# The edges of a two-block transformer on one TensorE-bound core: start, pooling mixer, second-stream means, conditioning products and output turned differently

## What was changed

- Start: the first weight unit is loaded in one unit's space as four DMAs of a quarter each, and split in quarters, interleaved with the input; the input is transposed two chunks to a bank, and its high and low parts are made straight from PSUM, two chunks at a time. The fp32 copies of the later chunks and the second unit's low part come afterwards.
- Pooling mixer: the low part of a group's mixed channels is written after the next weight unit's low part; the group products of the last two chunks go ahead of the last input window; the product's output is scaled straight from PSUM by both engines, with no fp32 copy.
- Second stream: its mean is taken in the second of the two products that start the next stage (in the MLA mixer in the product before), near its beginning, and its variance comes behind the splits.
- Conditioning: `period` is 4 in place of 5 in the first block, 2 as before in the next two feed-forwards, and 1 from the feed-forward ahead of the MLA mixer on.
- End: unscaled chunks, multiplied by the gain alone, are turned and squared-and-summed per token on TensorE (a one-column matmul) as they come; the root is of two columns; the scale is applied on the way out of PSUM, one half by ScalarE and one by VectorE, and stored with two DMAs.

```diff
@@ class Pe
-        self.period = 5
+        self.period = 4
@@ product
-                        self.second_mean if self.norming else midway)
+                        midway)
@@ start_products
-                            [() for _ in keys], midway=self.second_mean if self.norming else None, at=3)
+                            [() for _ in keys],
+                            midway=self.second_mean if self.norming and len(units) == len(takes) else None, at=1)
@@ transpose_in
-            ps = self.bank(name, d)
-            self.transpose(ps[:, 0:P], tok[:, 0, d * P:(d + 1) * P])
-            self.transpose(ps[:, P:2 * P], tok[:, 1, d * P:(d + 1) * P], ("full", (name, d)))
+            ps, t0 = self.bank(name, d) if d % 2 == 0 else ps, d % 2 * S
+            self.transpose(ps[:, t0:t0 + P], tok[:, 0, d * P:(d + 1) * P])
+            self.transpose(ps[:, t0 + P:t0 + S], tok[:, 1, d * P:(d + 1) * P],
+                           *([("full", (name, d - 1))] if d % 2 else ()))
+
+    def first_unit(self, view, x, keys):
+        self.taken = 1
+        if not self.k.marks.wet:
+            self.k.plan.append(([(512 * r, view[:, 2 * r:2 * r + 2, :]) for r in range(4)], UNIT, 0, None))
+        hi, lo = (self.m[n][0][:, :].rearrange("p (a b) -> p a b", a=DC) for n in ("hi", "lo"))
+        def chunk(c):
+            self.q.wait_ge(*self.at("lo_piece", c // 2))
+            return x(c)
+        self.product(0, hi, lo, DC, chunk, S, keys)
@@ ffn
-                    elif f1 == last and d0 == DC - 2 and out_norm:
-                        self.mean(out_norm, 0, self.m["tmp"][:, 0:S])
+                    elif out_norm == "rF" and d0 == DC - 2 and f0 == first:
+                        self.turn_out(range(DC // 2))
@@ pool_mixer
+        for g in (3, 2, 1):
+            window(g)
+        groups, group_hi, group_lo = self.take(a["pool_w_group"][0].rearrange("g (c p) e -> p (g c) e", p=P))
+        group(7)
+        group(6)
+        window(0)
+        for e in (5, 4, 3, 2, 1, 0):
+            group(e)
@@ mla_mixer
-        self.project(("mla_q2",), w_in[:, 256:384], 128, xq, S)
+        unit, hi, lo = self.take(w_in[:, 256:384].rearrange("(k p) n -> p k n", p=P))
+        self.product(unit, hi, lo, DC, xq, S, [("mla_q2", 0)], midway=self.second_mean)
+    def turn_out(self, chunks):
+        for half in {d // 4 for d in chunks}:
+            for t in range(2):
+                if half == 0:
+                    self.bank("squares_out", t)
+                self.bank("out", t, half)
+        for d in chunks:
+            self.q.wait_ge(*self.at("scaled", d))
+            for t in range(2):
+                self.transpose(self.k.ps("out", t, d // 4)[:, d % 4 * P:(d % 4 + 1) * P],
+                               self.k.tmp_chunks()[:, d, S + t * P:S + (t + 1) * P], ...)
+            self.q.wait_ge(*self.at("x_square", "rF", d, 0))
+            for t in range(2):
+                self.mm(self.k.ps("squares_out", t)[:, 0:1], self.k.tmp_chunks()[:, d, t * P:(t + 1) * P],
+                        self.m["mean_w"][:, 0:1], d == 0, d == DC - 1, ...)
@@ program, on TensorE and VectorE
+        self.period = 1
         self.ffn(6, "rC", None, "rD")
@@ class Act, norm_start
-        self.rms_chunks(name, layer, shift, 0, (5, 6))
+        self.rms_chunks(name, layer, shift, 0, (5, 6, 7))
         self.root(name, 1, S)
-        self.rms_chunks(name, layer, shift, 0, (7,))
@@ setup
+        self.first_high(0)
+        self.first_high(2)
+        self.first_piece(0)
+        self.first_high(4)
+        self.first_piece(1)
+        self.first_high(6)
+        self.first_piece(2)
+        self.first_piece(3)
@@ finish
-        self.root("rF", 0, 0)
-        for d in range(DC):
...
+        self.root("rF", 0, 0, 2)
+        for half in range(2):
+            self.q.wait_ge(*self.at("full", ("out", 0, half)))
+            self.q.e.activation(self.k.rows()[:, 0, half * 512:half * 512 + 512], self.k.ps("out", 0, half)[:, :],
+                                ACT.Copy, scale=self.m["stat"][:, 1, 0:1]).then_inc(...)
@@ class Dve, norm_start
-        self.rms_chunks(name, name, layer, shift, 0, (5, 6))
-        self.variance(name, 1, ("mean", name, 1), 1.0, RMS_EPS, S)
-        self.rms_chunks(name, name, layer, shift, 0, (7,))
+        self.rms_chunks(name, name, layer, shift, 0, (5, 6, 7))
         for _ in range(self.late):
             self.take()
         self.take(SPLIT_SLOTS - 1)
+        self.variance(name, 1, ("mean", name, 1), 1.0, RMS_EPS, S)
         self.newton(name, 1, S)
@@ pool_mixer
+        for g in (3, 2, 1):
+            self.take()
+            if g < 3:
+                low(g + 1)
+            window(g)
+        self.take()
+        pooled(7)
+        pooled(6)
+        self.take(SPLIT_SLOTS - 1)
+        low(1)
+        window(0)
+        pooled(5)
+        low(0)
+        for e in (4, 3, 2, 1, 0):
+            pooled(e)
@@ finish
-        for d in range(DC):
-            x = self.m["x"][:, d, 0:S]
-            self.q.wait_ge(*self.at("root", "rF", 0))
-            self.q.e.scalar_tensor_tensor(x, x, self.k.gain("final_g_2", d), y, ALU.mult, ALU.mult).then_inc(
-                *self.mark("final", ("scaled", d)))
+        for half in range(2):
+            self.q.wait_ge(*self.at("full", ("out", 1, half)))
+            self.q.e.tensor_scalar(self.k.rows()[:, 1, half * 512:half * 512 + 512], self.k.ps("out", 1, half)[:, :],
+                                   y[:, 1:2], None, ALU.mult).then_inc(...)
@@ class Sp
+        for t in range(2):
+            for half in range(2):
+                self.q.wait_ge(*self.at("row_half", t, half))
+            self.q.e.dma_start(out[:, t, :], self.k.rows()[:, t, :]).then_inc(...)
```

More of the change, by code:

```diff
@@ L146, in ps, with rows @@
         return self.m["banks"][self.use[key]]
+    def rows(self):
+        return self.m["work"][:, 0:2048].rearrange("p (t n) -> p t n", t=2)
     def tok(self):
@@ L392, in ffn @@
                 if i == 0 and f0 == 0:
-                    self.product(*self.take(gate[:, :, 0:2 * P]), DC, x, n, [("gate", 0, 0), ("gate", 0, 1)])
+                    self.first_unit(gate[:, :, 0:2 * P], x, [("gate", 0, 0), ("gate", 0, 1)])
                     self.columns()
@@ L515, in pool_mixer, with window, group @@
         h_hi, h_lo = self.k.h_views(S)
-        self.project(("pool_in",), a["pool_w_in"][0], D, self.inputs(epoch, 0, S), S, backwards=True)
-        unit, hi, lo = self.take(a["pool_w_group"][0].rearrange("g (c p) e -> p (g c) e", p=P))
-        for e in reversed(range(DC)):
+        view = a["pool_w_in"][0].rearrange("(k p) n -> p k n", p=P)
+        x = self.inputs(epoch, 0, S)
+        def window(g):
+            unit, hi, lo = self.take(view[:, :, 2 * g * P:(2 * g + 2) * P])
+            self.product(unit, hi, lo, DC, x, S, [("pool_in", 2 * g), ("pool_in", 2 * g + 1)])
+        def group(e):
             g, j = e // 2, (e % 2) * P
@@ L968, in setup, with first_high, first_piece @@
     def setup(self):
-        self.transpose_in("x0", 0)
+        self.first_high(0)
[6 more added lines that the diff above has]
+        self.first_piece(3)
+        self.split = self.place = 1
+        self.transpose_in("x0", 0)
+    def first_high(self, d):
+        self.q.wait_ge(*self.at("full", ("x", d)))
+        self.q.e.activation(self.m["in_hi"][:, d:d + 2, 0:S],
+                            self.k.ps("x", d)[:, :].rearrange("p (d t) -> p d t", d=2), ACT.Copy).then_inc(
+            *self.mark("in_hi", ("in_hi", "x0", d, 0)))
+    def first_piece(self, r):
+        raw, hi = (self.m[n][0][:, 512 * r:512 * r + 512] for n in ("raw", "hi"))
+        self.q.wait_ge(*self.at("raw_part", 0, 512 * r))
+        self.q.e.activation(hi, raw, ACT.Copy).then_inc(*self.mark("hi_split", ("hi_piece", r), ("hi", 0)))
     def transpose_in(self, name, s):
@@ L1123, in keep, with high, pooled @@
                 *self.mark("pool_u", ("free", ("pool_in", d))))
[L1124 to L1132, removed]
-        self.in_free = [("full", ("pool_in", 1))]
[L1134 to L1144, removed]
+            if d % 2 and d < DC - 1:
+                high(d // 2 + 1)
+        def high(g):
+            stat = self.m["stat"][:, g % 2, :].rearrange("p (d t) -> p d t", d=2)
+            self.q.wait_ge(*self.at("mixed32", g))
+            self.free(self.h_free)
+            self.q.e.activation(h_hi[:, 2 * g:2 * g + 2, :], stat, ACT.Copy).then_inc(
+                *self.mark("mixed_hi", ("mixed_hi", g)))
+        def pooled(e):
+            self.q.wait_ge(*self.at("full", ("pool_y", e)))
+            self.q.e.activation(h_hi[:, DC + e, :], self.k.ps("pool_y", e)[:, 0:S], ACT.Copy,
+                                scale=self.k.gain("pool_scale", e)).then_inc(*self.mark("pool_hi", ("pool_hi", e)))
+        for g in (3, 2, 1):
+            self.take()
+            keep(2 * g)
+            keep(2 * g + 1)
+        self.take()
+        pooled(7)
+        pooled(6)
+        self.take(SPLIT_SLOTS - 1)
+        keep(0)
+        keep(1)
```

(100 more changed lines are left out.)

42 lines of the change are left out of this document (21 added, 21 removed).

## The computation

```python
def _pool_mixer(x, w_in, w_group, scale, w_out):
    u = (x @ w_in).reshape(B, S, 4, 256)
    ...                               # centred window means over 2, 4, 8, 16 tokens
    mixed = mean - u
    y = jnp.einsum('bsgc,gce->bsge', mixed, w_group).reshape(B, S, D_MODEL) * scale
    return y @ w_out

def rmsnorm(x, g):
    return x * lax.rsqrt(jnp.mean(x * x, axis=-1, keepdims=True) + EPS) * g

def half_ffn(x, shift, scale, gate, g, w_gate, w_up, w_down):
    h = rmsnorm(x, g) * (1 + scale) + shift
    return x + 0.5 * gate * swiglu(h, w_gate, w_up, w_down)

def second_block(x, c, ctx, ...):
    for layer in range(DEPTH):        # DEPTH = 2
        mod_l = silu(c) @ ada_w[layer] + ada_b[layer]        # 9 vectors of 1024
        mod_c = silu(c_ctx) @ ada_w[layer] + ada_b[layer]
        x_l, x_c = half_ffn(x_l, ...), half_ffn(x_c, ...)    # 256 tokens each, D_MODEL = 1024, D_FF = 2816
        ...                           # mixer: Fourier + neighbourhood attention, then latent attention (MLA)
        x_l = half_ffn(x_l, ...)      # and x_c, but in the last layer
    return rmsnorm(x_l, final_g)
```

## Where the time went without the edit

| what | value |
|---|---|
| time, median of 3 runs (range) | 2969.41 us (2966.87 to 2969.79) |
| profiled execution: its own time, its span | 2967.14 us, 2965.1 us |
| TensorE matmul busy | 2833.6 us, 96% |
| VectorE, ScalarE busy | 1766.3 us (60%), 1122.9 us (38%) |
| DMA, mean over the span | 149 GB/s |
| mean granted TensorE clock | 0.983 |
| chain that ended last | TensorE 79%, VectorE 6%, ScalarE 3% |

### One profiled run, no edit

One profiled execution on the slowest core, in us unless ns is written; L12 is line 12 of the kernel. 1 busy time (PEld: TensorE's weight loads), 2 busy tenths in 40 slices (PEclk: granted clock), 3 DMA queues, 4 the chain that ended last, 5 costly groups with the idle time before them and its releaser, 6 DMA issues.

```text
span 2965.1 us, 44287 instructions
## 1 busy us (share of the span) xinstructions
PE 2833.6 (96%) x19076; PEld 2587.4 (87%) x19076; DVE 1766.3 (60%) x2405; ACT 1122.9 (38%) x1506; POOL 71.6 (2%) x52
## 2 busy tenths in 40 slices
PE   8997999999999899899999999999999999989898
PEld 7997999998999799888888868888888888877898
DVE  5767767766455677665555455555556555565754
ACT  4435544444455544332223353321223222255443
POOL 0000000000021100000000030000000000000000
PEclk9999999999999899999999999999999999999999
DMA  7663555666544266443433401444334353332552
GB/s 259 210 214 117 182 199 188 199 231 207 171 149 146 76 217 203 148 162 119 146 131 110 128 29 58 142 135 150 127 103 154 115 167 120 100 110 72 182 181 93
DMA packets 409352, 440.95 MB, mean 149 GB/s; under 512 B 20354, under 2 KB 369990, under 8 KB 409030
## 3 DMA queue, kind: packets, MB, share of 16 engines
q1 hardware_dynamic: 409014, 437.67, 44.9%
q10 hardware_dynamic: 144, 0.46, 0.1%
HBM read 433.11 MB, written 4.98 MB: 148 GB/s over the span
## 4 chain that ended last, share of the span: by engine, by line
PE 79%; DVE 6%; ACT 3%; issue 1%; POOL 0%; DVEq 0%; ACTq 0%
PE bank L262 78%; DVE lo L1445 1%; PE bank L273 1%; ACT hi L873 1%; ACT in_hi L932 0%; DVE ada_acc L1467 0%; DVE in_lo L1572 0%; DVE tmp L1561 0%; DVE tmp L1792 0%; DVE tmp L1814 0%; DVE tmp L1600 0%; DVE x L1666 0%; ACT tmp L942 0%; DVE soft L1925 0%; DVE stat L1548 0%
## 5 line engine op out<-in xcount | busy, mean ns | idle before, releaser
L262 PE MATMUL bank<-in_hi,hi 128*128 128x256 f32 (+1 forms) x3760 | 1196.1, 318 | 51.2 <-DVE in_lo L1844 19.0
L262 PE MATMUL bank<-in_lo,hi 128*128 128x256 f32 (+1 forms) x3760 | 1185.3, 315 | 0.0
L262 PE MATMUL bank<-in_hi,lo 128*128 128x256 f32 (+1 forms) x3760 | 1184.9, 315 | 0.0
L1445 DVE TENSOR_TENSOR lo<-raw,hi 128x2048 fp32r<-128x2048 f32 (+4 forms) x357 | 767.7, 2156 | 447.1 <-ACT hi L873 446.9
L873 ACT ACTIVATE hi<-raw 128x2048 fp32r<-128x2048 f32 (+4 forms) x357 | 641.5, 1801 | 614.9 <-PE bank L262 598.8
L262 PEld LDWEIGHTS bank<-in_hi,hi 128*128 128x128 f32 x3760 | 725.4, 193 | 105.7 <-issue 37.7
L262 PEld LDWEIGHTS bank<-in_lo,hi 128*128 128x128 f32 x3760 | 725.8, 193 | 41.6
L262 PEld LDWEIGHTS bank<-in_hi,lo 128*128 128x128 f32 x3760 | 725.3, 193 | 42.2
L262 PE MATMUL bank<-h_hi,hi 128*128 128x256 f32 (+1 forms) x1608 | 503.8, 313 | 9.8 <-DVE h_lo L1894 5.1
L262 PE MATMUL bank<-h_hi,lo 128*128 128x256 f32 (+1 forms) x1608 | 500.3, 311 | 0.0
L262 PE MATMUL bank<-h_lo,hi 128*128 128x256 f32 (+1 forms) x1608 | 500.1, 311 | 0.0
(11 more groups left out here) (154 smaller groups left out, 1830.1 us busy)
## 6 DMA issues: line engine op xcount, KB each, us to landing
raw<-in_ffn_w_gate SPq DMA_DIRECT2D x88, 1024.0 KB, 5.4
raw<-in_ffn_w_up SPq DMA_DIRECT2D x88, 1024.0 KB, 5.3
raw<-in_ada_w SPq DMA_DIRECT2D x72, 1024.0 KB, 5.0
raw<-in_ffn_w_down SPq DMA_DIRECT2D x64, 1024.0 KB, 4.9
raw<-in_attn_w_qkv SPq DMA_DIRECT2D x36, 1024.0 KB, 5.0
raw<-in_ffn_w_down SPq DMA_DIRECT2D x20, 768.0 KB, 4.5
raw<-in_ab_w_in SPq DMA_DIRECT2D x8, 1024.0 KB, 5.7
raw<-in_ffn_w_down SPq DMA_DIRECT2D x15, 512.0 KB, 3.5
```

The lines of the kernel that those rows point to most:

```text
L262: done = self.q.e.matmul(out, lhs, rhs, start=start, stop=stop)
L1445: self.q.e.tensor_tensor(lo[:, 0:n], raw[:, 0:n], hi[:, 0:n].bitcast(F32), ALU.subtract).then_inc(*self.mark("lo_split", ("lo", j)))
```

## Forecast, written ahead of the run

TensorE, busy 96% of the span, was taken as the bound, with only edge pauses to win; 6 + 5 + 6 + 5 - 1 + 4.5 = 25.5 us, less 3 us for reappearing waits, gave 2947 us, range 2938 to 2957 us.

## Measured

The edit hardly moved the run time (-0.49%).

| what | before | after |
|---|---|---|
| median time | 2968.57 us (4 runs) | 2953.23 us (2952.34 to 2954.87, 4 runs) |
| ratio, with its 95% interval | | 0.9951 (0.9936 to 0.9966) |
| span of the profiled execution | 2965.1 us | 2951.2 us |
| mean granted TensorE clock | 0.983 | 0.981 |

The change made the kernel 15.3 us faster, 0.5%. The forecast was 22.4 us less than the time known then, so the direction and the range held and the forecast gain was 1.46 times the measured one.

A forecast was written before the change was run, and what follows sets the result against it.

The forecast's parts named there:

- Bound by TensorE, won only at its pauses: Whole kernel: TensorE is busy 96% of the span, its large products stay, so only its pauses at the edges can go.
- Pooling, forecast 5 us: Pooling mixer: other products put between shorten the 5.1 us mixed low part wait and late unit low part waits by 5 us.
- Start, forecast 6 us: Kernel start: quarters and paired chunks make the first piece ready near 10 us, not 16.52 us; about 6 us go.
- the later quarters come faster than TensorE uses them: Start: after the first piece, the first unit's remaining quarters arrive faster than TensorE uses them; no size of its own.
- Second means, forecast 6 us: Waits for the sum of squares: three are second means; moving these a unit later saves about 6 us.
- Conditioning, forecast 5 - 1 us: Longest sum-of-squares wait: 5.39 us of VectorE products done before the MLA mixer save about 5 us; denser feed-forward may cost 1.
- End, forecast 4.5 us: Kernel end: two-column root and four half-row scalings bring the store's issue from 2960.65 to about 2956 us; 4.5 us go.
- The way to the other side: Conditioning at every tick delays low parts at twelve units some 2 us each; reordered starts wait; all 25 us lost, about 2972.
- waits that reappear: Whole kernel: 3 us taken off the summed gains for waits that come back one step later.

## Looking back

### Why the prediction was right in direction and nearly half too large

**The main cause.** The kernel is faster because four pauses of TensorE became shorter, and each part put back alone takes its share away again: the pooling mixer 6.6 us, the start 3.7 us, the spread of the conditioning products 3.7 us, the end 1.5 us, the second stream's means -0.2 us. The five sum to 15.3 us, the measured gain (2968.57 to 2953.23 us); that it fits to the tenth is luck. Each of the five is a difference of medians whose runs spread over 2 to 5 us, so single values are good to a microsecond or two, and all five lean on the same median of the changed kernel. The traces before and after give 5.2, 5.0, 4.1 (7.2 less the 3.1 of the moved groups), 2.1 and -0.3 us for them by stretches, the last for two of its four seams, and 2.0 us lost elsewhere.

**Bound by TensorE, won only at its pauses: right.** TensorE's busy time is 2833.6 us before and 2837.3 us after; nothing was saved in its work. What the forecast put at nothing is the clock: its granted mean was 0.983 before and 0.981 after, and in the start alone 1.5 us are lost to it.

**Pooling, forecast 5 us: right, 5.2 us by the trace and 6.6 us by putting it back.** The stretch shrank from 69.63 to 64.44 us. The waits for mixed and pooled low parts fell from 6.1 to 2.1 us; those for unit low parts, which the forecast counted in, only from 5.3 to 4.9. The timeline of the changed kernel shows what is left to wait for: VectorE writes a unit's low part before the mixed one, and still TensorE idles 4.08 us for the last input unit.

```profile
245.09 2.28 DVE L1516 TENSOR_TENSOR lo<-raw,hi 128x2048 fp32r<-128x2048 f32 x1
...
247.29 0.69 DVE L1961 TENSOR_TENSOR h_lo<-stat,h_hi 128x512 fp32r<-128x512 f32 x1
247.43 0.58 PE L265 MATMUL bank<-in_hi,hi 128*128 128x256 f32 x1 [4.08 <-DVE lo L1516]
```

**Start, forecast 6 us: the first product came 6.5 us earlier as forecast, 5.0 us remained by the trace, 3.7 us by putting it back.** The first product moved from 16.52 to 10.01 us. The 48 products of the first unit took 6.2 us instead of 8.3 us, since they ran at the higher clock almost at once (last section). Then TensorE stood 3.83 us for the gains and biases, whose small DMAs (36 KB at most) are issued behind 4 MB of weights. After that pause it ran at the lower clock until 24.1 us, so that the second to sixth unit took 30.4 us instead of 28.9 us. And the 16 transposes of the context stream, also two chunks to a bank now, took 1.7 us instead of 3.4 us, as a wait of 1.23 us for the copy of a chunk is gone. That is 6.5 + 2.1 - 3.8 - 1.5 + 1.7 = 5.0 us; the forecast had only the first term. The step that failed is "the later quarters come faster than TensorE uses them", taken as all that follows: it looked at the unit's own data, and not at the next thing TensorE waits for. The Trainium skill, page "DMA: Bandwidth & Descriptors", section "Queues, rings and completion order", says that on each DMA engine the descriptors of a ring are consumed in order; by that rule, rows issued behind the weights land behind them, and the trace agrees: a unit of weights lands about 11.9 us after its issue, so the last one ahead of the rows, issued at 6.14 us, near 18 us, and the rows were there at 20.03 us, with the DMA moving about 340 GB/s from 10 us on. The rows are also issued one by one from 8.81 to 15.86 us. No run issued them earlier, so what that would give back is not shown.

**Second means, forecast 6 us: wrong, 0 us.** This is the largest miss, and two steps failed. The prediction read the waits for the sum of squares as the price of where the mean stands, three of them at 2.9 us; the trace has four second means, with waits of 2.9, 6.0, 2.9 and 1.4 us, 13.2 us in all. They were mostly the price of VectorE's list at that seam, with its own waits for ScalarE (VectorE is busy for 14.4 of the 20 us around the first seam): residual additions, squares' sum, eight scaled chunks with their low parts, and the next unit's low part. After the move TensorE waits there 2.8, 4.5, 2.8 and 2.1 us for low parts of the input, and 2.5 us more for a unit's low part at the fourth. With the mean moved away TensorE stopped 2.82 us for chunk 5's low part, at 1627.81 us, where it had stopped 2.89 us for the sum of squares; with chunks 5 to 7 also moved ahead it stopped 4.04 us for the next unit's low part, and the kernel took 2952.2 us against 2953.2. The kernel before already shows it:

```profile
1628.90 0.88 DVE L1561 SCALAR_TENSOR_TENSOR tmp<-x,gain,stat 128x256 f32<-128x256 f32 x2
1629.96 0.88 DVE L1572 SCALAR_TENSOR_TENSOR in_lo<-tmp,mod,in_hi 128x256 fp32r<-128x256 f32 x2 [0.18 <-ACT in_hi L932]
```

The low parts of chunks 5 and 6, which TensorE needs twelve products behind the mean, were themselves written only from 1629.96 us on, after the mean's start at 1629.13 us; with the mean away, TensorE, which did its last product at 1625.96 us, would come to them after twelve products of 0.12 us, near 1627.5 us, and still stand for nearly 3 us. Reading one step past the wait would have put the term near zero at this seam.

The second step is what the move does behind the pause, which the forecast put at 3 us for all its terms. Between the same products, and against the kernel with the means put back alone, the move gained 0.5, 0.4 and 0.6 us at three seams: the waits were 1.7, 1.4 and 0.4 us shorter, and at the first two the same products then took over a microsecond longer (86.0 against 84.8 us busy at the first, at a granted clock of 0.98 against 1.00). At the seam into the latent attention mixer it lost 2.1 us, with waits of 2.1 and 2.5 us for low parts where 1.4 and 0.9 us had been.

**Conditioning, forecast 5 - 1 us: right in mechanism, 3.7 us measured.** The 5.39 us of products in front of the sum of squares went, and the wait fell from 7.5 to 3.8 us, not by the full 5.4: VectorE now stands 1.45 us for ScalarE's high part of the weight unit whose low part is in between. TensorE's own share, 16 one-column instructions for each finished piece, only moved. Two groups of it, about 1.8 us each, are the rest of the 7.2 us that the last feed-forward's first part gained. The tail of the second layer's first feed-forward, before and then after, with one group fewer, shows what a group costs (us from:to, length, busy us and instructions of TensorE, its weight loads, VectorE, ScalarE and GpSimd, granted clock, DMA share, GB/s):

```profile
2544.90:2603.30 58.40, 58.40 (x379) 53.42 (x377) 32.30 (x53) 19.34 (x25) 0.00 (x0) 1.00 0.23 68
```

```profile
2541.30:2597.90 56.60, 56.60 (x363) 51.65 (x362) 27.56 (x44) 19.39 (x25) 0.00 (x0) 1.00 0.21 61
```

Sixteen instructions are 1.8 us there; stages that got a group more in the first block pay for it (132.95 to 134.43 us in one). Two stretches in and behind the fourth feed-forward lost another 2.0 us; of these 0.9 us are a longer wait for the sum of squares, and the remaining 1.0 us goes with the clock: from 1226.1 to 1281.7 us before, 307 matmuls were busy for 45.66 us at 0.91, and from 1222.3 to 1279.0 us after, the same 307 for 46.73 us at 0.88.

**End, forecast 4.5 us: the tail was right, the net was 2.1 us.** From the last product to the end the kernel takes 9.5 us in place of 14.1, which is 4.6 us. The forecast left out that turning the first four chunks stands in TensorE's stream: two transposes and two one-column matmuls take 0.62 us for each chunk (2928.93, 2929.51, ...), 2.4 us in all, in a stretch where TensorE has no idle time, and that stretch grew from 63.5 to 66.0 us. Work taken off the tail of the critical engine was put earlier on the same engine.

**The way to the other side, low parts late at twelve units and reordered starts that wait for low parts instead of the means: the first half not seen, the second half came true at the seams, where it took back the 6 us of the second means.** At one conditioning unit for every tick TensorE does not wait in the feed-forward where it applies. The feared waits of 2 us at twelve units are not there; all waits for a unit's low part sum to 10.7 us, against 9.9 us before when the 6.8 us of the start are left out.

**The sum.** Forecast 6 + 5 + 6 + 5 - 1 + 4.5 = 25.5 us, less 3 for waits that reappear. Measured, by parts put back: 3.7 + 6.6 - 0.2 + 3.7 + 1.5 = 15.3 us. What reappears costs far more than the 3 us put aside: 6 us at the second means, mostly in waits for low parts; 3.8 us of waiting and 1.5 us of lower clock at the start, against 2.1 and 1.7 us that were not forecast; and 2.5 us of turned chunks in front of the end. The term missed most is the second means, 6 us for nothing; the next is the end, 4.5 for 1.5 to 2.1 us.

### What to carry to other kernels

When a wait is to be taken away, look at what the waiting engine needs next and when the trace has that written; the gain is the distance to that second time, not the length of the wait. At a seam where one vector engine writes everything the matmuls need, moving one item of its list mostly changes the name of the wait; take work off the list (as with the conditioning products) or fill the pause with other matmuls (as in the pooling mixer). Work moved from the tail into an earlier stretch of the critical engine is free only where that engine idles. And a gain counted in waiting is not yet a gain in time: compare the whole stretch between the same products, since later waits and the granted clock can take it back.

### What the runs showed of the hardware that was not expected

The first products of the changed kernel ran fast almost at once. In the kernel before, TensorE did 16 transposes to 9.8 us, was idle for 6.75 us, and its products then started every 0.21 us until 22 us:

```profile
21.17 0.41 PE L262 MATMUL bank<-in_hi,hi 128*128 128x256 f32 x1
21.39 0.41 PE L262 MATMUL bank<-in_lo,hi 128*128 128x256 f32 x1
...
22.17 0.28 PE L262 MATMUL bank<-in_hi,lo 128*128 128x256 f32 x1
22.29 0.28 PE L262 MATMUL bank<-in_hi,hi 128*128 128x256 f32 x1
```

In the changed kernel the idle time behind the transposes was 0.31 us, and from 10.53 us on products start every 0.12 us. These are the engine's two levels, 1.2 and 2.4 GHz, read off the spacing, since the granted clock of these stretches stands as 1.00 in both traces. It gave back 2.1 us in the first unit. The pause of 3.83 us behind that unit then took 1.5 us of it again: from 20.66 to 24.1 us products start every 0.21 us, and here the granted clock shows it (columns as in the other stretches):

```profile
20.88 0.42 PE L265 MATMUL bank<-in_hi,hi 128*128 128x256 f32 x1
21.09 0.41 PE L265 MATMUL bank<-in_lo,hi 128*128 128x256 f32 x1
```

```profile
20.60:24.10 3.50, 3.50 (x19) 3.50 (x19) 0.00 (x0) 3.47 (x7) 0.00 (x0) 0.51 1.02 404
```

The Trainium skill, page "TensorE: Matmul & The Clock Gate", section "Back-to-back issue gap", gives the gap of a product by itself as its columns over 1.2 GHz at the lower level, which is an estimate of 213 ns for 256 columns, and the trace agrees with 0.21 us. For the higher level its formula makes an estimate of 109 ns, and the trace shows 0.12 us for these fp32 products with a weight load each, so here the measurement decides.

A matmul of one column in fp32 is not cheap: a chunk's two transposes of 128 columns and its two products of one column come to 0.62 us, of which the products, four instructions in the trace, hold TensorE for 0.37 us, about as long as three products of 256 columns. The 16 one-column instructions of a conditioning group take about 1.8 us in the same way.
